# Up-projection weights loaded as every fourth row, with the normed rows, scale and shift put in that order

## The chip, the cores and the metric

The kernel runs on all 8 cores of one Trainium2 chip, each with 64 of the 512 tokens and with its own copy of every weight read from HBM. There is no exchange between the cores. The metric is device time in microseconds of the slowest core. Before the change it is 854.59 us, the median of 3 runs (853.8 to 859.06).

## The reference

One layer: latent attention, then an MLP with squared ReLU. Both are wrapped in RMS norms with a learned gain, and in a shift, a scale and a gate that come from a conditioning vector through a large matrix (`ada_w`, 2 x 2048 x 6144). The half that matters here:

```python
def sublayer(x, c_act, w_ada, b_ada, g_pre, g_post, fn):
    shift, scale, gate = jnp.split(c_act @ w_ada + b_ada, 3, axis=-1)
    h = rmsnorm(x, g_pre) * (1 + scale[:, None, :]) + shift[:, None, :]
    return x + gate[:, None, :] * rmsnorm(fn(h), g_post)

def squared_relu_mlp(h, w_up, w_down):
    return jnp.square(jax.nn.relu(h @ w_up)) @ w_down      # 2048 -> 8192 -> 2048, all float32
```

## The kernel before

**The stream of weights.** All weights are cut into units of 128 partitions x 8 KB (1 MB). They pass through one ring of 14 buffers, `raw`, in an order fixed ahead (`ORDER`, from `stream_order`): `ada` units for shift, scale and gate, then the attention weights (`cq`, `ckv`, `uq`, `uk`, `uv`, `wo`) with `ada` units strewn in, then the MLP in 16 chunks of 512 hidden columns, four `up` and four `dn` units for each (`STEPS`), with two `ada` units after each of the first steps. SyncE issues one DMA for each unit (L348). Before issuing unit u it waits until the readers of unit u-14, which had the same buffer, are through (`read`, L343), and, from the first `uq` unit on, until unit u-3 has landed (`filled`, L345, `FLYING` = 3). So three transfers are in flight at a time.

**Who reads a unit.** Products in full float32 cost TensorE several passes, so most MLP units are split into a high and a low float32r part: ScalarE copies the high part (`hi`, L541), VectorE subtracts it from the weight (`lo`, L858), and TensorE multiplies both (L1167, L1168). An `up` unit with i % 4 == 2 isn't split; TensorE reads it straight from `raw` (L1185). `ada` units are summed by VectorE, scaled by an entry of the activated conditioning vector (L678), and TensorE adds the partitions up (`col_sum`, L948) into columns: entry 128 k + p of shift, scale or gate stands in partition p, column k of `vec`.

**Layout of the MLP's units.** An `up` unit is laid out on the host (`tiles(w, 4)`, L1304): chunk c, unit i, partition p holds rows 512 i + 128 k + p (k = 0 to 3) of its 512 columns, as one run of 8 KB. In HBM the 128 runs of a unit follow one another. A `dn` unit is read by `source` (L233) otherwise: the four units of a chunk are seen as 512 runs of 8 KB, and partition p of unit i gets run 4 p + i. So a `dn` transfer reads 128 runs of 8 KB that are 32 KB apart, and the four of a chunk together cover the same 4 MB. The order of the hidden values that this asks for is got by reading `up_rows` at a step of four (`tiled_by_four`, L1196).

**From attention to MLP.** After the last `wo` matmul ScalarE takes the mean squares of the mixer's rows (L552, L554), VectorE applies the gate and the norm and adds the residual (L833 to L842) into `res`, columns of `scale` and `gain` follow (L844, L845), and the second norm is applied into `x2n` (64 rows x 2048, L852). TensorE turns `x2n` into 16 tiles of 128 x 64 (L1161). VectorE multiplies by the gain and adds the shift (L865, L867), and `h2` is split into high and low (L566, L870). Then the first `up` product can start. VectorE does `lo(("up", 0))` between L852 and L865. The buffers of the ring fill meanwhile.

Of the kernel before, what the change touches and what calls it, by code (L numbers as in the profile page):

```python
# [26 lines left out]
ALU = mybir.AluOpType  # L27
# [3 lines left out]
P = 128  # L31
CORES = 8
D = 2048
KT = D // P
TOK = 512
OWN = TOK // CORES
# [16 lines left out]
GATE1, SHIFT2, SCALE2, GATE2 = (32, 48, 64, 80)  # L53
# [4 lines left out]
C_PRE = C_C + KT  # L58
# [90 lines left out]
def trunk(nc, xt, x_own, pos, mask, params, kv_gain, units, out):  # L149
    ctx = ExitStack()  # L150

    def sb(name, shape, dt=F32):
        return ctx.enter_context(nc.sbuf_tensor(name, shape, dt))

    def sem(name):
        return ctx.enter_context(nc.semaphore(name))
# [19 lines left out]
    wide = sb("wide", [P, 512])  # L176
    mask_u = sb("mask_u", [P, P], F32R)
    ident = sb("ident", [P, P])
# [3 lines left out]
    pcol = sb("pcol", [P, N_PC])  # L182
    vec = sb("vec", [P, 8 * ACCS])
    gain = sb("gain", [P, 2, KT])
    gcol = sb("gcol", [P, KT])
    csil = sb("csil", [P, 2, KT])
    stat = sb("stat", [P, 64])
    ps = ctx.enter_context(nc.psum_tensor("ps", [P, 8, 512], F32))

# [23 lines left out]
    res, gate = (area[i][0:OWN, :] for i in (1, 3))  # L213
# [5 lines left out]
    x2n = area[2][0:OWN, :]  # L219
# [5 lines left out]
    blocks = [slice(n * 512, (n + 1) * 512) for n in range(4)]  # L225
# [7 lines left out]
    def source(x):  # L233

        kind, i = x
        if kind == "dn":
            return units[kind][4 * (i // 4):4 * (i // 4) + 4].rearrange("u p n -> (u p) n").rearrange("(p u) n -> u p n", u=4)[i % 4]
        return units[kind][i]

# [16 lines left out]
    def parts_of(x):  # L256

        slot = PART[x] % SPLIT
        return split[:, slot, 0, :], split[:, slot, 1, :]

    def tiled_by_four(v):

        return v.rearrange("p (m k) -> p k m", k=4)

    def tiled(v, n):
# [25 lines left out]
    r_sq, r_sum, r_sd, xn2_done, h2_ps, h2_mod, h2_hi, h2_lo = (sem(n) for n in (  # L291
        "r_sq", "r_sum", "r_sd", "xn2_done", "h2_ps", "h2_mod", "h2_hi", "h2_lo"))
    up_out, ut_ps, relu_done, sqr_done, hid_hi, hid_lo = (sem(n) for n in (
        "up_out", "ut_ps", "relu_done", "sqr_done", "hid_hi", "hid_lo"))
    res_up, sq_fold, c_spread, late_ps = sem("res_up"), sem("sq_fold"), sem("c_spread"), sem("late_ps")
    out_done, out_put = sem("out_done"), sem("out_put")

    def filled(eng, x):

        u = AT[x]  # L300
        eng.wait_ge(raw_full[u % RAW], 16 * (u // RAW + 1))
        return raw[:, u % RAW, :]
# [90 lines left out]
    def _(act):  # L393
# [143 lines left out]
        def hi(x):  # L537
            n = PART[x]
            src = filled(act, x)
            used(act, SPLITS[n - SPLIT] if n >= SPLIT else ("uv", 3))  # L540
            A(parts_of(x)[0], src, ACT.Copy).then_inc(hi_done, 1)  # L541
# [47 lines left out]
        def piece_hi_of(x, n):  # L589

            src = filled(act, x)
            used(act, SPLITS[PART[x] - SPLIT])
            A(parts_of(x)[0][:, blocks[n]], src[:, blocks[n]], ACT.Copy).then_inc(piece_hi, 1)
# [39 lines left out]
    def _(dve):  # L633
        own = [0]
        V = nc.vector

        def link(op_):

            own[0] += 1
            op_.then_inc(dve_own, 1)  # L640
            dve.wait_ge(dve_own, own[0])

        V.memset(eps_col, EPS)
        V.memset(ones[:], 1.0).then_inc(ones_done, 1)
        dve.wait_ge(pos_full, 16)
# [104 lines left out]
        for t in range(TT):  # L750
            V.scalar_tensor_tensor(out=ckv[:, t, :], in0=ps[:, t, :], scalar=stat[:, 8 + t:9 + t], in1=kv_row,
                                   op0=ALU.mult, op1=ALU.mult).then_inc(kv_mul, 1)
# [10 lines left out]
        for i in (4, 5):  # L763
            used(dve, ("uq", i))
            v = ps[:, (5, 7)[i % 2], :].rearrange("p (a i q) -> p a i q", a=4, i=2)[:, :, 0, :]
# [4 lines left out]
            op_ = V.tensor_tensor(pair_sin[64:128, a], v[0:64], sin[64:128], ALU.mult)  # L770
# [3 lines left out]
        for r in range(4):  # L774
            rows, cols = slice(32 * r, 32 * r + 32), slice(OWN * (r % 2), OWN * (r % 2) + OWN)
# [46 lines left out]
        for q in range(1, 4):  # L822
# [4 lines left out]
                               in1=pcol[:, C_PRE + KT:C_PRE + KT + 8], op0=ALU.add, op1=ALU.mult)  # L827
        ada(80 - done[0])

        for n in range(4):  # L830
            dve.wait_ge(y_sq, n + 1)
            dve.wait_ge(gate_out, n + 1)
            V.tensor_tensor(y[:, blocks[n]], ps[0:OWN, n, :], gate[:, blocks[n]], ALU.mult).then_inc(y_gate, 1)  # L833
        dve.wait_ge(y_sq, 4)
        V.reduce_sum(stat[0:OWN, 28:29], stat[0:OWN, 24:28], AX_X).then_inc(y_sum, 1)
        dve.wait_ge(y_sd, 1)
        link(V.reciprocal(stat[0:OWN, 30:31], stat[0:OWN, 29:30]))
# [3 lines left out]
        for n in range(4):  # L841
            V.scalar_tensor_tensor(out=res[:, blocks[n]], in0=y[:, blocks[n]], scalar=y_inv, in1=res[:, blocks[n]],  # L842
                                   op0=ALU.mult, op1=ALU.add).then_inc(res_done, 1)
        columns(9)  # L844
        V.scalar_tensor_tensor(out=gain[:, 1, 8:16], in0=vec[:, SCALE2 + 8:SCALE2 + 16], scalar=1.0,  # L845
                               in1=pcol[:, C_PRE + KT + 8:C_PRE + 2 * KT], op0=ALU.add, op1=ALU.mult)
        dve.wait_ge(r_sq, 4)
        V.reduce_sum(stat[0:OWN, 48:49], stat[0:OWN, 44:48], AX_X).then_inc(r_sum, 1)
        dve.wait_ge(r_sd, 1)
        link(V.reciprocal(stat[0:OWN, 50:51], stat[0:OWN, 49:50]))  # L850
        for n in range(4):
            V.tensor_scalar(x2n[:, blocks[n]], res[:, blocks[n]], stat[0:OWN, 50:51], None, ALU.mult).then_inc(xn2_done, 1)  # L852

        def lo(x):
            src = filled(dve, x)
            dve.wait_ge(hi_done, PART[x] + 1)
            high, low = parts_of(x)
            V.tensor_tensor(low, src, high.bitcast(F32), ALU.subtract).then_inc(lo_done, 1)  # L858

        lo(("up", 0))  # L860
        dve.wait_ge(res_done, 4)
        for g in (0, 1):
            dve.wait_ge(h2_ps, g + 1)
            v = h2_f[:, 8 * g:8 * g + 8, :]
            link(V.tensor_tensor(v, ps[:, g, :].rearrange("p (k q) -> p k q", k=8),  # L865
                                 gain[:, 1, 8 * g:8 * g + 8].unsqueeze(2).broadcast_to([P, 8, OWN]), ALU.mult))
            V.tensor_tensor(v, v, vec[:, SHIFT2 + 8 * g:SHIFT2 + 8 * g + 8].unsqueeze(2).broadcast_to([P, 8, OWN]),  # L867
                            ALU.add).then_inc(h2_mod, 1)
            dve.wait_ge(h2_hi, g + 1)
            V.tensor_tensor(h2[:, 8 * g:8 * g + 8, 1, :], v, h2[:, 8 * g:8 * g + 8, 0, :].bitcast(F32),  # L870
                            ALU.subtract).then_inc(h2_lo, 1)
# [22 lines left out]
        for step in STEPS[1:]:  # L894
            kind, c = step
# [21 lines left out]
        for n in range(4):  # L917
# [10 lines left out]
                               op0=ALU.mult, op1=ALU.add).then_inc(out_done, 1)  # L928
        dve.wait_ge(y_gate, 5)
        for q in (0, 1):  # L930
# [3 lines left out]
                                        op0=ALU.mult, op1=ALU.mult))  # L934
# [4 lines left out]
    def _(pe):  # L939
        M = nc.tensor.matmul  # L940
# [33 lines left out]
        for k in range(KT):  # L974
            op_ = nc.tensor.transpose(ps[0:OWN, 2 + k // 4, k % 4 * P:(k % 4 + 1) * P], feat[:, k, 0:OWN], ident[:])
# [8 lines left out]
        for j in range(4):  # L984
# [3 lines left out]
            for i in range(4):  # L988
                k = 4 * j + i
                first, last = k == 0, k == KT - 1  # L990
                pe.wait_ge(h_mod, k + 1)
                op_ = M(ps[0:OWN, 5, :], feat[:, k, 0:OWN], w_q[:, i, :], start=first, stop=last)
                if i == 3:
                    op_.then_inc(unit_used, 1)
                for t in range(TT):
                    op_ = M(ps[:, t, :], feat[:, k, t * P:(t + 1) * P], w_kv[:, i, :], start=first, stop=last)  # L996
# [9 lines left out]
        for rc in range(LT):  # L1006
            op_ = nc.tensor.transpose(ps[:, 7, rc * OWN:(rc + 1) * OWN], cq_rows[:, rc * P:(rc + 1) * P], ident[0:OWN, 0:OWN])
# [4 lines left out]
        for i in range(6):  # L1012
# [3 lines left out]
            for m in range(4):  # L1016
                for k in range(LT):
                    op_ = M(ps[:, (5, 7)[i % 2], m * P:(m + 1) * P], w[:, k, m * P:(m + 1) * P], cq_mv[:, k, :],
                            start=k == 0, stop=k == LT - 1)
            op_.then_inc(unit_used, 1)  # L1020
            if i == 3:
                pe.wait_ge(kv_mul, TT)
                for rc in range(LT):
                    for t in range(TT):
                        op_ = nc.tensor.transpose(ps[:, rc, t * P:(t + 1) * P], ckv[:, t, rc * P:(rc + 1) * P], ident[:])
# [4 lines left out]
        for h in range(HEADS):  # L1030
            i, n = divmod(h, 4)
# [7 lines left out]
            for rc in range(LT):  # L1039
                op_ = M(ps[:, (5, 7)[h % 2], rc * P:(rc + 1) * P], w[:, n, rc * P:(rc + 1) * P], q_rows[:, c:c + P],  # L1040
                        start=True, stop=True)
# [113 lines left out]
        col_sum(9)  # L1155


        pe.wait_ge(xn2_done, 4)
        for g in (0, 1):
            for k in range(8 * g, 8 * g + 8):  # L1160
                op_ = nc.tensor.transpose(ps[:, g, (k % 8) * OWN:(k % 8 + 1) * OWN], x2n[:, k * P:(k + 1) * P], ident[0:OWN, 0:OWN])  # L1161
# [61 lines left out]
        for step in STEPS[1:]:  # L1223
            kind, c = step
# [47 lines left out]
        for h in (0, 1):  # L1272
            pe.wait_ge(y_sq, 5 + h)
            op_ = M(ps[:, 0, 0:1], fold[:], stat[:, 32 + h:33 + h], start=h == 0, stop=h == 1)
# [11 lines left out]
def build_program(bacc):  # L1286
    nc = bacc.Bacc("TRN2", target_bir_lowering=False, num_devices=CORES, dynamic_dma_scratch_size=1024)

    def inp(name, shape, dt=F32):
        return nc.dram_tensor(name, shape, dt, kind="ExternalInput").ap()  # L1290

    xt, x_own = inp("xt", (P, KT, TOK)), inp("x_own", (OWN, D))
    pos, mask = inp("pos", (1, TOK), I32), inp("mask", (1, TOK))
    params, kv_gain = inp("params", (P, N_PC)), inp("kv_gain", (1, LORA))
    units = {kind: inp(f"w_{kind}", (n, P, 1024 if kind == "rope" else UNIT)) for kind, n in KINDS.items()}
    out = nc.dram_tensor("out", (OWN, D), F32, kind="ExternalOutput").ap()
    trunk(nc, xt, x_own, pos, mask, params, kv_gain, units, out)
    return nc
# [75 lines left out]
```

## Time and profile before

| | |
|---|---|
| runs | 854.59 us median of 3 (853.8 to 859.06) |
| the profiled execution | 859.03 us, of which the slowest core's span is 856.5 us |
| spans of the 8 cores | 842.2 to 856.5 us (core 5 is the slowest, core 4 has 852.6 us, core 0 853.1 us, core 7 847.0 us) |
| bytes moved | 280.53 MB, 328 GB/s over the span |
| busy on the slowest core | TensorE 713.3 us (83%), VectorE 560.2 us (65%), ScalarE 319.9 us (37%) |
| chain that ended last | DMA 55%, TensorE 32%, VectorE 7%, ScalarE 3% |

The span is the time from the first to the last instruction on one core. Rows below are of the slowest core, 5, unless their group names another.

### The profile page before, as it was taken

The numbers are of one execution on the slowest core, as the hardware profiler recorded it, in microseconds if no ns is written. First come the engines' busy times: TensorE is split into PE (matmuls) and PEld (weight loads), VectorE is DVE, ScalarE is ACT, GpSimd is POOL, SyncE is SP. The second block draws the span as 40 slices with busy tenths as digits, with TensorE's granted clock in tenths as the row PEclk, the third lists the DMA queues.
The fourth block names the chain that finished last, engine by engine and source line by source line (L and its number), as shares of the span: only waits on it lengthen the run. The fifth ranks groups of instructions, "written<-read, shape, count | busy, mean of one in ns | idle before, by whom it ended". The sixth has DMA issues, their size and how long they took to land.

```text
span 856.5 us, 7139 instructions; the slowest of 8 cores (842.2 to 856.5 us)
## 1 busy us (share of the span) xinstructions
PE 713.3 (83%) x2588; PEld 441.8 (52%) x2588; DVE 560.2 (65%) x471; ACT 319.9 (37%) x335; POOL 5.0 (1%) x18
## 2 busy tenths in 40 slices
PE   5977986988799999999587977677878787888887
PEld 2733333378657674533355655544556554555564
DVE  3766767666477583524678779776666776766675
ACT  2440011031211120000546544445556665555663
POOL 1000000000000000000000000000000000000000
PEclk9868888899997888787679889998999999999989
DMA  9999999999999999999999999999999999999997
GB/s 274 338 338 336 331 335 343 303 319 318 324 323 328 329 334 324 333 334 336 329 340 334 336 328 330 337 324 341 338 335 332 335 332 336 330 331 321 327 331 254
DMA packets 39256, 280.53 MB, mean 328 GB/s; under 512 B 4403, under 2 KB 4787, under 8 KB 5302
## 3 DMA queue, kind: packets, MB, share of 16 engines
q1 hardware_dynamic: 38832, 279.72, 98.5%
q8 instruction: 20, 0.33, 0.1%
q10 hardware_dynamic: 390, 0.36, 0.1%
q14 instruction: 14, 0.11, 0.1%
HBM read 279.54 MB, written 0.52 MB: 327 GB/s over the span
## 4 chain that ended last, share of the span: by engine, by line
DMA 55%; PE 32%; DVE 7%; ACT 3%; issue 2%; SPq 1%; ACTq 0%; DVEq 0%
DMA raw<-w_dn 18%; DMA raw<-w_up 18%; DMA raw<-w_ada 12%; PE ps L1114 8%; DMA raw<-w_ckv 4%; PE ps L1078 4%; PE ps L1055 4%; DVE split L858 3%; DVE acc L678 2%; PE ps L1091 2%; DMA raw<-w_uk 2%; PE ps L1167 2%; PE ps L996 2%; PE ps L970 2%; PE ps L1168 2%
## 5 line engine op out<-in xcount | busy, mean ns | idle before, releaser
L858 DVE TENSOR_TENSOR split<-raw,split 128x2048 fp32r<-128x2048 f32 x111 | 253.3, 2291 | 113.9 <-ACT split L541 113.8
L541 ACT ACTIVATE split<-raw 128x2048 fp32r<-128x2048 f32 x111 | 211.2, 1911 | 153.0 <-DMA raw<-w_up 78.1
L678 DVE SCALAR_TENSOR_TENSOR acc<-raw,csil,acc 128x1024 f32<-128x1024 f32 x169 | 216.9, 1283 | 56.5 <-DMA raw<-w_ada 50.1
L1167 PE MATMUL ps<-split,small 128*128 128x512 f32 x256 | 106.2, 415 | 34.5 <-DVE split L858 34.3
L1167 PE MATMUL ps<-split,h_parts 128*128 128x512 f32 x192 | 88.6, 461 | 52.2 <-DVE split L858 49.2
L1168 PE MATMUL ps<-split,small 128*128 128x512 f32 x256 | 101.6, 397 | 0.0
L1167 PEld LDWEIGHTS ps<-split,h_parts 128*128 128x128 f32 x192 | 41.4, 216 | 83.6 <-issue 42.0
L1168 PE MATMUL ps<-split,h_parts 128*128 128x512 f32 x192 | 83.4, 434 | 0.0
L1167 PEld LDWEIGHTS ps<-split,small 128*128 128x128 f32 x256 | 48.9, 191 | 59.7 <-issue 51.0
L1114 PE MATMUL ps<-raw,heads 128*64 128x512 f32 x128 | 68.7, 702 | 0.0
L996 PE MATMUL ps<-raw,feat 128*128 128x512 f32 x128 | 64.2, 647 | 0.0
L1185 PE MATMUL ps<-raw,feat 128*64 128x512 f32 x128 | 58.6, 600 | 0.0
L1168 PEld LDWEIGHTS ps<-split,small 128*128 128x128 f32 x256 | 48.9, 191 | 8.9 <-issue 0.2
L996 PEld LDWEIGHTS ps<-raw,feat 128*128 128x128 f32 x128 | 25.0, 206 | 42.1 <-issue 42.1
L1168 PEld LDWEIGHTS ps<-split,h_parts 128*128 128x128 f32 x192 | 41.5, 216 | 8.2
L429 ACT ACTIVATE feat<-feat,vec,gain 128x512 f32<-128x512 f32 x16 | 11.7, 802 | 86.7 <-DVE gain L690 86.7
L1114 PEld LDWEIGHTS ps<-raw,heads 128*64 128x64 f32 x128 | 20.1, 158 | 46.4 <-issue 46.4
L948 PE MATMUL ps<-ones,acc 128*128 128x1 f32 x176 | 26.0, 277 | 14.7 <-DVE acc L678 14.7
L948 PEld LDWEIGHTS ps<-ones,acc 128*128 128x128 f32 x176 | 25.8, 231 | 20.8 <-DVE acc L678 12.5
L687 DVE TENSOR_TENSOR vec<-ps,pcol 128x8 f32<-128x8 f32 x11 | 1.8, 163 | 51.5 <-PE ps L948 51.5
L1078 PE MATMUL ps<-work_p,latent 128*128 128x256 f32 x128 | 34.3, 436 | 0.0
L1185 PEld LDWEIGHTS ps<-raw,feat 128*64 128x64 f32 x128 | 16.3, 138 | 34.2 <-issue 34.2
(176 smaller groups left out, 629.9 us busy)
## 6 DMA issues: line engine op xcount, KB each, us to landing
raw<-w_ada SPq DMA_DIRECT2D x95, 1024.0 KB, 10.0
raw<-w_up SPq DMA_DIRECT2D x64, 1024.0 KB, 9.5
raw<-w_dn SPq DMA_DIRECT2D x64, 1024.0 KB, 9.3
raw<-w_wo SPq DMA_DIRECT2D x16, 1024.0 KB, 9.4
raw<-w_uq SPq DMA_DIRECT2D x6, 1024.0 KB, 9.8
feat<-xt SPq DMA_DIRECT2D x4, 1024.0 KB, 11.5
raw<-w_cq SPq DMA_DIRECT2D x4, 1024.0 KB, 34.2
raw<-w_ckv SPq DMA_DIRECT2D x4, 1024.0 KB, 34.0
```

Of the source, the lines that this page charges most:

```text
L541: A(parts_of(x)[0], src, ACT.Copy).then_inc(hi_done, 1)
L678: op_ = V.scalar_tensor_tensor(out=to, in0=src[:, k], scalar=csil[:, 0, row:row + 1], in1=to, op0=ALU.mult, op1=ALU.add)
L858: V.tensor_tensor(low, src, high.bitcast(F32), ALU.subtract).then_inc(lo_done, 1)
L948: op_ = M(ps[:, sum_bank(a), i:i + 1], acc[:, a % 2, i * P:(i + 1) * P], ones[:, 0:1], start=a > 0, stop=a > 0 or i == 7)
L970: M(ps[:, 7, :], ones[:], sq_ring[:, k % 2, :], start=k == 0, stop=k == KT - 1).then_inc(sq_ps, 1)
L996: op_ = M(ps[:, t, :], feat[:, k, t * P:(t + 1) * P], w_kv[:, i, :], start=first, stop=last)
L1055: M(o, qp[:, k, p * P:(p + 1) * P], ckv_t[:, k, :], start=k == 0, stop=False)
L1078: op_ = M(o, ckv[:, k, rc * P:(rc + 1) * P], p_t[:, k, 256 * g:256 * g + 256], start=k == 0, stop=k == TT - 1)
L1114: op_ = M(ps[0:OWN, n, :], qn[:, h, :], w[:, blocks[n]], start=h == 0, stop=h == HEADS - 1)
L1167: M(o, st, low[:, cols], start=first, stop=False)
L1168: return M(o, st, high[:, cols], start=False, stop=last)
L1185: op_ = M(ps[0:OWN, 2 + c % 2, :], h2_f[:, 4 * i + k, :], w[:, blocks[k]], start=False, stop=False)
```

## The change

`source` reads `up` units as it read `dn` units: partition p of unit j gets run 4 p + j of the chunk's four units. With p = 32 g + m, that run holds the `up` rows 512 g + 128 k + 4 m + j. The activations have to meet it in that order. `x2n` is written in the order (j, k, g, m), a write of which the innermost index steps by 512 elements. Scale (with gain) and shift, which stand by columns, are put in the same order: VectorE builds four selection matrices in `wide` out of `ident` (four copies of 128 x 128), TensorE multiplies each by the 16 columns of gain and of shift (8 matmuls into bank 6), and VectorE copies the wanted blocks out (four copies of 32 partitions x 32 elements) into the new tile `mod`. L865 and L867 read `mod` in place of `gain` and `vec`. Number and size of the DMAs, the order of the stream and all other work stay.

```diff
     def source(x):
         kind, i = x
-        if kind == "dn":
+        if kind in ("dn", "up"):
             return units[kind][4 * (i // 4):4 * (i // 4) + 4].rearrange("u p n -> (u p) n").rearrange("(p u) n -> u p n", u=4)[i % 4]
         return units[kind][i]
...
+    def every_fourth(j):
+        return wide[:, P * j:P * j + P]
+
+    def by_row(v):
+        return v.rearrange("p (j k g m) -> p g k m j", j=4, k=4, g=4)
...
+        def selectors():
+            to = wide[:].rearrange("p (j g m) -> p j g m", j=4, g=4)
+            src = ident[:].rearrange("p (m j) -> p j m", j=4)
+            for g in range(4):
+                V.tensor_copy(to[:, :, g], src).then_inc(select_done, 1)
...
         dve.wait_ge(y_sq, 4)
+        selectors()
         V.reduce_sum(stat[0:OWN, 28:29], stat[0:OWN, 24:28], AX_X).then_inc(y_sum, 1)
...
         V.scalar_tensor_tensor(out=gain[:, 1, 8:16], in0=vec[:, SCALE2 + 8:SCALE2 + 16], scalar=1.0,
-                               in1=pcol[:, C_PRE + KT + 8:C_PRE + 2 * KT], op0=ALU.add, op1=ALU.mult)
+                               in1=pcol[:, C_PRE + KT + 8:C_PRE + 2 * KT], op0=ALU.add, op1=ALU.mult).then_inc(gain_2, 1)
...
         for n in range(4):
-            V.tensor_scalar(x2n[:, blocks[n]], res[:, blocks[n]], stat[0:OWN, 50:51], None, ALU.mult).then_inc(xn2_done, 1)
+            V.tensor_scalar(by_row(x2n)[:, n], res[:, blocks[n]].rearrange("p (k m j) -> p k m j", k=4, m=32), stat[0:OWN, 50:51], None, ALU.mult).then_inc(xn2_done, 1)
...
         lo(("up", 0))
+        dve.wait_ge(mod_turned, 1)
+        turned = ps[:, 6, 0:8 * KT].rearrange("p (j s kk) -> p s j kk", j=4, s=2)
+        for g in range(4):
+            rows = slice(32 * g, 32 * g + 32)
+            V.tensor_copy(mod[rows].rearrange("p s (j k) -> p s j k", j=4), turned[rows, :, :, 4 * g:4 * g + 4]).then_inc(mod_done, 1)
+        dve.wait_ge(mod_done, 4)
...
-                                 gain[:, 1, 8 * g:8 * g + 8].unsqueeze(2).broadcast_to([P, 8, OWN]), ALU.mult))
-            V.tensor_tensor(v, v, vec[:, SHIFT2 + 8 * g:SHIFT2 + 8 * g + 8].unsqueeze(2).broadcast_to([P, 8, OWN]),
+                                 mod[:, 0, 8 * g:8 * g + 8].unsqueeze(2).broadcast_to([P, 8, OWN]), ALU.mult))
+            V.tensor_tensor(v, v, mod[:, 1, 8 * g:8 * g + 8].unsqueeze(2).broadcast_to([P, 8, OWN]),
...
         col_sum(9)
+        pe.wait_ge(select_done, 4)
+        pe.wait_ge(gain_2, 1)
+        for j in range(4):
+            for s, v in enumerate((gain[:, 1, :], vec[:, SHIFT2:SHIFT2 + KT])):
+                op_ = M(ps[:, 6, (2 * j + s) * KT:(2 * j + s + 1) * KT], every_fourth(j), v, start=True, stop=True)
+        op_.then_inc(mod_turned, 1)
         pe.wait_ge(xn2_done, 4)
```

## Rows read from the trace of the kernel before

**Rows 1.** The page: busy tenths of the DMA engines in 40 slices

```profile
DMA  9999999999999999999999999999999999999997
```

**Rows 2.** What SyncE waited for, 385 to 840 us: total, times, longest

```profile
SPq L301 <- DMA raw<-w_dn: 180.7, 64, 4.0
SPq L301 <- DMA raw<-w_up: 176.4, 64, 3.6
...
SPq L348 <- DVE split L858: 1.2, 5, 0.3
```

**Rows 3.** DMA issues, cores 5 and 0 alike: median us from issue to landing

```profile
raw<-w_up SPq DMA_DIRECT2D x64, 1024.0 KB, 9.5
raw<-w_dn SPq DMA_DIRECT2D x64, 1024.0 KB, 9.3
```

**Rows 4.** The same view, core 4, whose `up` line is that of rows 3

```profile
raw<-w_dn SPq DMA_DIRECT2D x64, 1024.0 KB, 9.2
```

**Rows 5.** The same view, core 7, whose `dn` line is that of rows 3

```profile
raw<-w_up SPq DMA_DIRECT2D x64, 1024.0 KB, 9.2
```

**Rows 6.** Timeline of SyncE, core 5, longest runs of a kind: start, us, issues

```profile
769.55 23.29 SPq L348 DMA_DIRECT2D raw<-w_up  x8
795.51 34.70 SPq L348 DMA_DIRECT2D raw<-w_dn  x12
832.83 0.33 SPq L348 DMA_DIRECT2D raw<-w_ada  x1
```

**Rows 7.** The same view, core 0

```profile
767.18 22.25 SPq L348 DMA_DIRECT2D raw<-w_up  x8
792.38 33.86 SPq L348 DMA_DIRECT2D raw<-w_dn  x12
```

**Rows 8.** The same view, core 7

```profile
761.02 22.32 SPq L348 DMA_DIRECT2D raw<-w_up  x8
785.70 34.58 SPq L348 DMA_DIRECT2D raw<-w_dn  x12
```

**Rows 9.** Timeline between attention and MLP, core 5: start us, us, work

```profile
411.75 1.95 PE L948 MATMUL ps<-ones,acc 128*128 128x1 f32 x16
...
412.55 1.28 ACT L554 ACT_TABLE_LOAD   x1
...
413.18 0.14 DVE L835 TENSOR_REDUCE stat<-stat 64x1 f32<-64x4 f32 x1
...
417.28 0.16 DVE L845 SCALAR_TENSOR_TENSOR gain<-vec,pcol 128x8 f32<-128x8 f32 x1
...
419.12 1.67 DVE L852 TENSOR_SCALAR feat<-feat,stat 64x512 f32<-64x512 f32 x4
420.71 2.28 DVE L858 TENSOR_TENSOR split<-raw,split 128x2048 fp32r<-128x2048 f32 x1
...
420.85 1.97 PE L1161 MATMUL ps<-ident,feat 64*128 64x64 f32 x16 [7.16 <-DVE feat L852]
```

**Rows 10.** VectorE groups by form, core 5: busy us, mean ns of one

```profile
L842 DVE SCALAR_TENSOR_TENSOR feat<-feat,stat 64x512 f32<-64x512 f32 x4 | 2.7, 737 | 0.0
...
L898 DVE COPY gcol<-pcol 128x8 f32<-128x8 f32 x1 | 0.2, 165 | 0.0
```

**Rows 11.** Timeline, core 5: last read of `up` unit 2's buffer, its next issue

```profile
434.39 3.91 PE L1185 MATMUL ps<-raw,feat 128*64 128x512 f32 x8
...
441.31 9.78 SPq L348 DMA_DIRECT2D raw<-w_up  x4
```

**Rows 12.** The same timeline, core 4

```profile
434.84 4.01 PE L1185 MATMUL ps<-raw,feat 128*64 128x512 f32 x8
...
439.46 4.26 SPq L348 DMA_DIRECT2D raw<-w_up  x2
```

More of the change, by code:

```diff
@@ L186, in trunk @@
     csil = sb("csil", [P, 2, KT])
+    mod = sb("mod", [P, 2, KT])
     stat = sb("stat", [P, 64])
@@ L295, in trunk @@
     res_up, sq_fold, c_spread, late_ps = sem("res_up"), sem("sq_fold"), sem("c_spread"), sem("late_ps")
+    select_done = sem("select_done")
+    gain_2, mod_turned, mod_done = sem("gain_2"), sem("mod_turned"), sem("mod_done")
     out_done, out_put = sem("out_done"), sem("out_put")
```

## The prediction

> **What bounds the kernel.** I read the page first. The DMA engines are at nine tenths or more in 39 of 40 slices [rows 1], while TensorE is busy for 83% of the span; no engine is as full as the DMA. The next view is what SyncE waits for, as SyncE issues every weight. In the MLP (385 to 840 us) it waits 180.7 us for `dn` landings and 176.4 us for `up` landings, once for each of the 64 units of either kind, and only 1.2 us for VectorE to free a buffer [rows 2]. So the stream sets the pace: a unit is issued when the one three places ahead has landed, and no compute is late enough to hold it. The MLP ends a fixed tail after its last unit lands. The question is therefore what one `up` transfer costs in the stream, and whether the work added between attention and MLP makes a buffer free too late.
>
> **Term 1: the pitch of the 64 `up` transfers.** The trace already holds both patterns beside each other, in the same order, with three in flight: `up` reads 1 MB in one piece, `dn` reads 128 runs of 8 KB, 32 KB apart. I price one by the other, in two ways.
>
> First, the median from issue to landing. On core 5 it is 9.5 us for `up` and 9.3 us for `dn`, and the same on core 0 [rows 3]; on core 4 it is 9.5 and 9.2 us [rows 3, 4], on core 7 9.2 and 9.3 us [rows 3, 5]. Over the eight cores (cores 0, 4, 5 and 7 are shown) the means are 9.39 and 9.25 us. With three in flight a transfer's share of the stream is a third of that, so the difference is 0.14 / 3 = 0.046 us for a unit, and 64 x 0.046 = 2.9 us.
>
> Second, the two long runs of one kind near the end, where neighbours are of the same kind too. On core 5 eight `up` issues take 23.29 us, twelve `dn` issues 34.70 us [rows 6]. One issue by itself takes 0.33 us (the third row), so there are 7 intervals in 22.96 us, 3.28 us each, and 11 intervals in 34.37 us, 3.12 us each. Core 0 has 3.13 and 3.05 us [rows 7], core 7 3.14 and 3.11 us [rows 8]. The means over the eight cores are 3.166 and 3.093 us: 0.073 us for a unit, 64 x 0.073 = 4.7 us.
>
> Both say that a `dn` transfer is a little cheaper. Some of the first three intervals of each run still belong to landings of the other kind, and both differences are small beside the spread, so I take the middle: -3.8 us. The bounds: core 5's own long runs give -0.155 x 64 = -9.9 us; core 7's medians give +0.1 / 3 x 64 = +2.1 us. Whether the two patterns in turn cost or gain something in themselves no row shows; I put it at nothing, inside these bounds.
>
> The Trainium skill, DMA: Bandwidth & Descriptors, "Latency and other measured facts", speaks against the change: tiles whose rows lie at a large power-of-two pitch load more slowly, 207 GB/s at 512 KiB beside 214 for a padded pitch. Taken over to 32 KB as an estimate, that would be 3.4% more for each `up` unit, some +7 us. The medians of `dn` at this pitch don't show it: on seven of eight cores they point the other way.
>
> **Term 2: work added between attention and MLP.** It moves the moment at which the first `up` product starts.
> - Four selector copies, 128 x 128 each, ahead of L835. A copy of 128x8 takes 165 ns [rows 10]; by this case's rates for 512 elements (0.74 us for L842) 128 elements can't cost more than 0.3 us. I take 0.2, 0.8 in all (0.66 to 1.2). They start at 413.2 us. ScalarE's square root behind L835 can't start before its table is loaded, at 413.83 us [rows 9], which hides 0.5 us. Left: 0.35 us (0.2 to 0.7).
> - Eight matmuls of 16 columns behind `gain_2`. The same number with one column takes 1.95 us (L948, 16 records for 8 products) [rows 9]. They can start when L845 ends, 417.44 us, and are through by 419.4, ahead of the last write of `x2n` at 420.8 us, for which TensorE waits idle. Cost nothing; without that cover 2 us. What is queued behind them on TensorE are the transposes L1161, which start no later for it.
> - Four writes of `x2n` with an innermost step of 2 KB. They take 1.67 us now, 0.42 us apart. If the strided write loses the faster rate of one-source operations, they cost like L842 of the same shape, 737 ns each and 2.73 us in all: +1.1 us (0 to 1.1). I take 1.1.
> - Four copies of 32 x 32 out of PSUM, behind `lo` of `up` 0, which ends at 423.0 us, just after the transposes (422.8) [rows 9]. Each like the 165 ns copy, and a wait on their semaphore: +0.7 us, all on the path to L865.
>
> Sum: 0.35 + 0 + 1.1 + 0.7 = 2.1 us, bounds 0.9 and 2.5 us. VectorE's later `lo` and `ada` work, ScalarE's high parts and TensorE all start that much later. Who waits for them is SyncE, for a free buffer. The tightest place is the buffer of `up` unit 2, which TensorE reads straight out of the ring: on core 5 the read ends at 438.30 us and the buffer's next issue is at 441.31 us, a margin of 3.0 us [rows 11]. A shift of 2.1 us leaves 0.9 us. So the cost is nothing on core 5. On core 4 the read ends at 438.85 us and the issue is at 439.46 us, 0.6 us [rows 12]: there one issue comes up to 1.5 us late, with two other transfers still in flight, on a core whose span is 852.6 us, 3.9 us below the slowest. I take 0; bounds 0 and +2.5 us (all of the shift, with the ring's cover gone). Behind this place the margin grows, as compute is faster than the stream, and the shift is made up before the tail. The tail's own work isn't touched.
>
> **The sum.** -3.8 + 0 = -3.8 us. The profiled execution would go from 859.0 to 855.2 us. It lies 4.4 us above the median of the runs, 854.6 us, so for the median I forecast 850.8 us.
>
> **Rivals.**
> 1. *The patterns cost the same* and the differences are those of place and chance: no more than -1 to +1 us, 854.6 us. For it: the difference is 1.5 to 2% of one transfer and core 7 has it the other way; DMA engines are full in either part. Against it: seven cores of eight agree in either reading.
> 2. *The pitch costs when nothing else is in flight.* Now `dn` units share the stream with units read in one piece; afterwards nearly all MLP traffic is at the pitch. It would cost at least what core 7's medians give, +2.1 us: 856.7 us. Against it: in the twelve `dn` units in a row no core is slower than 3.14 us. This is the way in which the rule of DMA: Bandwidth & Descriptors in the Trainium skill would come out.
> 3. *The ring runs dry of free buffers* (slower). If the shift is over 3.0 us, `up` unit 8 is issued late on core 5, and the stream has a gap there, once: a shift of 5 us would give +2 us beside no gain from the pitch, 856.6 us. It decides from 3.0 us with its sign alone, and from some 6.8 us on it takes up the whole gain. The bound of 2.5 us speaks against it; a strided write much dearer than L842 would speak for it.
> 4. *A larger gain*, as core 5's own long runs have it: -9.9 us, 844.7 us. Against it: it is the largest of eight cores, and the mean is half.
>
> That the pattern isn't changed is no rival: the same expression that gives `dn` its pitch serves `up`.
>
> **How the numbers follow.** The forecast (-1 to -7.5 us) gets 0.60, rival 1 0.22, rival 2 0.08, rival 3 0.04, rival 4 0.06. The likeliest gives 850.8 us. Below, the range takes in most of the way to rival 4, 846.0 us; above it takes in rivals 1 to 3 as priced, 857.5 us, to which the spread of the runs also reaches. A change of 1%, 8.5 us, is about what a measurement here can tell from none. Only rival 4 gets there below 846.0 us, and I give it 0.06; over 863.1 us needs rival 2 several times its price, 0.02; within 1% 0.92.
>
> **What would show it.** Medians from issue to landing of `up` at or below those of `dn`, and the run of eight `up` near 3.10 us an interval, would show term 1 right; 3.17 or more shows it wrong. L852 near 2.7 us, the start of L865 at some 2.1 us after 422.9 us, and SyncE's waits for buffers still some 1 to 3 us in all, show term 2. The prediction is wrong if the last `dn` issue of core 5, now at 829.9 us (795.51 + 34.70 - 0.33), doesn't come some 3 us earlier, or if SyncE waits for TensorE at `up` unit 8.

## The result and the profile after

The changed kernel takes 851.51 us, the median of 22 runs (849.24 to 855.82), beside 854.57 us of 22 runs of the kernel before. The ratio is 0.9963, with a 95% interval of 0.9953 to 0.9973: 3.2 us faster (2.3 to 4.0 us). The forecast was -3.8 us and 850.8 us. The profiled execution took 852.73 us; its slowest core is now core 7.

The page after, span and the DMA's busy tenths, beside [rows 1]:

```profile
span 850.9 us, 7180 instructions; the slowest of 8 cores (846.0 to 850.9 us)
...
DMA  8999999999999999999999999999999999999997
...
HBM read 279.54 MB, written 0.52 MB: 329 GB/s over the span
```

The same bytes pass in less time; the DMA is as full as it was. What SyncE waited for on core 7 from 385 to 840 us, total, times and longest, the view of [rows 2]:

```profile
SPq L312 <- DMA raw<-w_dn: 178.1, 64, 3.8
SPq L312 <- DMA raw<-w_up: 172.0, 64, 3.4
...
SPq L359 <- PE ps L1199: 1.5, 6, 0.3
SPq L359 <- DVE split L877: 1.0, 3, 0.4
```

SyncE still waits for landings, and for compute only in crumbs. The median from issue to landing on core 7, the view of [rows 3 to 5]:

```profile
raw<-w_up SPq DMA_DIRECT2D x64, 1024.0 KB, 9.2
raw<-w_dn SPq DMA_DIRECT2D x64, 1024.0 KB, 9.3
```

Over the eight cores the mean of these medians was 9.39 us for `up` and 9.25 us for `dn`; it is 9.21 and 9.28 us now. Only the kind whose pattern was changed got cheaper. A third of 0.18 us, 64 times, is 3.8 us.

Now the MLP's stretch, from the first `up` issue to the last `dn` issue. The timeline of SyncE on core 5 before begins it with this row, and [rows 6] end it at 829.9 us:

```profile
391.16 3.26 SPq L348 DMA_DIRECT2D raw<-w_up  x2
```

On core 7 after, the first and the last run of issues in it:

```profile
390.57 9.79 SPq L359 DMA_DIRECT2D raw<-w_up  x4
...
790.18 34.72 SPq L359 DMA_DIRECT2D raw<-w_dn  x12
```

The last issue is at 790.18 + 34.72 - 0.33 = 824.6 us. The stretch takes 434.0 us where it took 438.7. Worked out so for all cores, it was 433.7 to 438.7 us with a mean of 436.5, and is 432.8 to 434.8 us with a mean of 433.8: 2.7 us less in the mean, 3.9 us less on the core where it is longest. The stretch ahead of it starts no earlier (mean 386.6 us before, 387.2 us after) and the rest of the span behind it takes 27.0 us in both. So in these two profiled executions the difference lies in the MLP's stream. They are single executions, and one core's span differs by several us from one to the next; over all executions the mean of the eight cores' spans is 847.1 us with the change and 849.3 us for the kernel before (its 35 executions in the first comparison), 2.2 us less.

What was added between attention and MLP, on core 7 after, beside [rows 9]:

```profile
412.97 1.28 ACT L565 ACT_TABLE_LOAD   x1
412.99 0.68 DVE L851 TENSOR_TENSOR feat<-ps,feat 64x512 f32<-64x512 f32 x1 [0.37 <-ACT wide L563]
413.60 0.80 DVE L659 COPY wide<-ident 128x128 f32<-128x128 f32 x4
414.31 0.15 DVE L854 TENSOR_REDUCE stat<-stat 64x1 f32<-64x4 f32 x1
414.50 0.30 ACT L565 ACTIVATE stat<-stat 64x1 f32<-64x1 f32 x1 [0.24 <-DVE stat L854]
...
418.23 0.58 PE L1187 MATMUL ps<-gain,wide 128*128 128x16 f32 x2 [3.77 <-DVE gain L864]
...
419.78 2.40 DVE L871 TENSOR_SCALAR feat<-feat,stat 64x512 f32<-64x512 f32 x4
...
421.21 0.59 PE L1187 MATMUL ps<-vec,wide 128*128 128x16 f32 x2
422.00 2.28 DVE L877 TENSOR_TENSOR split<-raw,split 128x2048 fp32r<-128x2048 f32 x1
...
424.19 0.84 DVE L884 COPY mod<-ps 32x32 f32<-32x32 f32 x4
...
425.06 0.69 DVE L890 TENSOR_TENSOR feat<-ps,mod 128x512 f32<-128x512 f32 x1
```

From the end of the last gated block (L851, 413.67 us) to the first use of `mod` (L890, 425.06 us) it takes 11.39 us. Before, from the end of L833 (413.25 us) to L865 (422.92 us), it took 9.67 us. The shift is 1.7 us. The four selector copies cost 0.80 us, of which the table load hides most: the square root starts 0.83 us behind L851 where it started 0.60 us behind L833. The four strided writes take 2.40 us where they took 1.67, the copies into `mod` 0.84 us. The eight matmuls (two records each) take 3.6 us (418.23 to 421.80) and are through 0.4 us before the transposes may start.

Does a buffer come free too late? The view of [rows 11], on core 7 after:

```profile
436.31 4.42 PE L1216 MATMUL ps<-raw,feat 128*64 128x512 f32 x8
440.76 4.01 SPq L359 DMA_DIRECT2D raw<-w_up  x2
```

The read of `up` unit 2's buffer ends at 440.73 us and `up` unit 8 is issued at 440.76, as soon as it may. By the landing three units ahead it could have gone 0.1 us earlier; on core 6 SyncE's longest wait for such a read is 0.6 us. The margin of 3.0 us that core 5 had before isn't there on this core. Counted from the end of the last gated block, the read ends after 27.1 us here and after 25.1 us on core 5 before: 1.7 us of that are the shift, 0.3 us are slower work. The landing comes after 27.0 us here and 28.1 us there, as the stream is further ahead on this core; that took the last 1.1 us. The granted clock has a part in the slower work: the same eight records take 4.42 us here against 3.91 us there. The busy times of 425 to 445 us, core 7 after first and core 5 before second, with the granted clock, the DMA's share and GB/s at the end:

```profile
425.00:445.00 20.00, 15.25 (x38) 9.03 (x38) 13.01 (x13) 4.97 (x5) 0.00 (x0) 0.64 1.00 336
```

```profile
425.00:445.00 20.00, 15.55 (x40) 9.45 (x40) 13.70 (x11) 7.00 (x7) 0.00 (x0) 0.75 1.00 334
```

A mean of 0.64 is time spent partly at 1.2 and partly at 2.4 GHz, with more of it at 1.2 GHz than where the mean is 0.75. The margin is just used up, and the DMA engines stay at a share of 1.00 in that stretch.

### The profile page after: what moved, and what is told of

Same layout as the page of the kernel before. It is cut to its first block, busy times and chain, and to the rows that moved or that the text cites. A ratio compares the mean times of both kernels' runs of the same rounds, so it can differ in the third digit from the quotient of the medians.

```text
span 850.9 us, 7180 instructions; the slowest of 8 cores (846.0 to 850.9 us)
## 1 busy us (share of the span) xinstructions
PE 727.2 (85%) x2604; PEld 454.3 (53%) x2604; DVE 561.4 (66%) x479; ACT 320.3 (38%) x335; POOL 5.0 (1%) x18
## 4 chain that ended last, share of the span: by engine, by line
DMA 48%; PE 38%; DVE 8%; ACT 3%; issue 2%; DVEq 0%; SPq 0%; ACTq 0%
DMA raw<-w_up 17%; DMA raw<-w_ada 16%; DMA raw<-w_dn 10%; PE ps L1139 8%; DVE split L877 5%; PE ps L1080 4%; PE ps L1103 4%; PE ps L1198 3%; PE ps L1216 3%; PE ps L1199 3%; DMA raw<-w_uq 2%; ACT split L552 2%; PE ps L1116 2%; DVE acc L696 2%; DMA raw<-w_uk 2%; PE ps L995 2%
## 5 line engine op out<-in xcount | busy, mean ns | idle before, releaser
L1198 PE MATMUL ps<-split,h_parts 128*128 128x512 f32 x192 | 90.1, 469 | 42.9 <-DVE split L877 39.2
L1199 PE MATMUL ps<-split,h_parts 128*128 128x512 f32 x192 | 85.1, 443 | 0.0
L1198 PEld LDWEIGHTS ps<-split,h_parts 128*128 128x128 f32 x192 | 42.5, 222 | 74.5 <-issue 37.9
L1216 PE MATMUL ps<-raw,feat 128*64 128x512 f32 x128 | 61.5, 625 | 0.0
L1199 PEld LDWEIGHTS ps<-split,h_parts 128*128 128x128 f32 x192 | 42.8, 223 | 8.5
L1080 PE MATMUL ps<-latent,work_q 128*128 128x512 f32 x64 | 35.0, 699 | 0.0
```

Source lines behind the costliest of these rows:

```text
L1080: M(o, qp[:, k, p * P:(p + 1) * P], ckv_t[:, k, :], start=k == 0, stop=False)
L1198: M(o, st, low[:, cols], start=first, stop=False)
L1199: return M(o, st, high[:, cols], start=False, stop=last)
L1216: op_ = M(ps[0:OWN, 2 + c % 2, :], h2_f[:, 4 * i + k, :], w[:, blocks[k]], start=False, stop=False)
```

## The experiments

The theory: a unit read as 128 runs 32 KB apart is read a little faster than one read in one piece, whichever unit it is, and the work that the order asks for is hidden by the ring. The kernels were compared in three sets of runs, each against its own runs of the kernel before, which took 853.88, 842.91 and 840.90 us in them. Only ratios are compared between sets.

### The first comparison: which part of the change does it

**The pitch alone** (`e1_pitch_only`), on the kernel before:

```diff
-        if kind == "dn":
+        if kind in ("dn", "up"):
```

> The kernel before with the pitch of the up units alone: rows, scale and shift stay in the old order, so the activations meet the wrong weight rows and the output is not the reference's; the work is otherwise that of before. Theory (the pitch makes an up transfer cheaper, the added work is hidden): the whole gain, ratio to before 0.995 to 0.997, median from issue to landing of up 9.2 us as in the changed kernel. Rival (the gain comes from the moved start of the MLP or from another state of the buffers, not from the pitch): ratio 1.000.

Measured: 851.78 us, ratio 0.9969 (0.9950 to 0.9987). The whole gain, within the interval, without any of the added work. The medians on its slowest core, 1, which by itself can't show it, as they are rounded to 0.1 us and differ from core to core:

```profile
raw<-w_up SPq DMA_DIRECT2D x64, 1024.0 KB, 9.3
raw<-w_dn SPq DMA_DIRECT2D x64, 1024.0 KB, 9.2
```

Over the eight cores the mean of `up` is 9.24 us, that of `dn` 9.26 us. The mean of the MLP's stretch is 434.6 us, against 433.8 us with the full change.

**The added work alone** (`e2_reorder_only`), on the changed kernel:

```diff
-        if kind in ("dn", "up"):
+        if kind == "dn":
```

> The changed kernel with up units read in one piece again, all the added reordering work kept (so the activations are in the wrong order for the weights). Theory: the added 1.7 us between attention and MLP is hidden by the ring, ratio to before 0.999 to 1.001, median of up 9.4 us. Rival (the added work costs and the pitch gains more than is seen): ratio 1.001 to 1.003.

Measured: 854.42 us, ratio 1.0008 (0.9990 to 1.0026). The `up` medians are back at 9.36 us in the mean. The added work costs nothing that shows, at most 2.2 us by the upper bound. The mean of the MLP's stretch is 434.8 us here, hardly more than the 434.6 us of `e1_pitch_only`, though `up` is read in one piece. So the stretch of a single execution doesn't tell these two kernels apart, and the case for the pitch rests on the times and on the medians. On one core, 6, it does hold SyncE once; the wait over the MLP, and the read and issue of that buffer:

```profile
SPq L359 <- PE ps L1216: 2.2, 1, 2.2
```

```profile
430.85 3.65 PE L1216 MATMUL ps<-raw,feat 128*64 128x512 f32 x8
434.53 6.99 SPq L359 DMA_DIRECT2D raw<-w_up  x4
```

That core has the shortest span of the eight all the same, 842.9 us. One wait of 2.2 us, with two other transfers still in flight, doesn't show in it.

**No pitch anywhere** (`e3_none_pitched`), on the kernel before. It undoes for `dn` what the change does for `up`, and tells a property of the transfer from one of the mixture:

```diff
-        if kind == "dn":
+        if kind == "none":
```

> The kernel before with dn units read in one piece too, so that no transfer is at a pitch (the hidden rows then meet the wrong down rows). Theory (a property of one transfer, whichever unit it is): dn becomes as dear as up was, 9.25 to 9.4 us, and the time goes up by as much as the change took off, ratio 1.003 to 1.005. Rival (the gain comes from all MLP traffic having one pattern, from no longer changing between two): ratio 0.996 to 0.998, as in the changed kernel.

Measured: 857.0 us, ratio 1.0033 (1.0016 to 1.0051). The medians on its slowest core, 0:

```profile
raw<-w_up SPq DMA_DIRECT2D x64, 1024.0 KB, 9.4
raw<-w_dn SPq DMA_DIRECT2D x64, 1024.0 KB, 9.4
```

All traffic has one pattern here too, and it is the slowest of the set, so it isn't the change between two patterns that costs. With none, one (`dn`) and both kinds at the pitch the kernel takes 857.0, 853.88 and 851.78 us, that is 3.1 and 2.1 us for 64 units each. The mean of the MLP's stretch is 438.1 us with none.

**Nearly everything at the pitch** (`e4_all_pitched`), on the changed kernel:

```diff
-        if kind in ("dn", "up"):
+        if kind in ("dn", "up", "ada", "cq", "ckv", "uk", "uv", "wo"):
```

> The changed kernel with ada, cq, ckv, uk, uv and wo units read at the pitch too (only uq and the rotary unit stay in one piece); these products then use permuted rows and the output is not the reference's. Theory: another 0.04 us for each of some 60 more units issued with three in flight, 2 to 3 us, and less for the early ones, which wait in a deep queue: ratio to before 0.992 to 0.995. Rival (the gain is special to the MLP): ratio 0.996 to 0.997, as the changed kernel.

Measured: 848.74 us, ratio 0.9942 (0.9926 to 0.9958), as the theory has it. In its profile the MLP's stretch has a mean of 434.8 us, no shorter than with the change or with the pitch alone, but it begins at 383.7 us in the mean where it began at 387.2 us after the change and at 386.2 us in `e1_pitch_only`. The five kernels that read the units ahead of the MLP in one piece (before, after, `e1` to `e3`) begin it at 385.7 to 387.2 us. The further gain lies ahead of the MLP, where the units were that now are at the pitch.

The mean of the eight cores' spans, taken over all executions, varies less than the time of the slowest core and says the same more sharply (the standard error of each mean is 0.2 or 0.3 us):

| kernel | read at 32 KB | added work | mean span, us |
|---|---|---|---|
| `e3_none_pitched` | none | no | 851.2 |
| before | `dn` | no | 849.3 |
| `e2_reorder_only` | `dn` | yes | 849.2 |
| `e1_pitch_only` | `dn`, `up` | no | 847.1 |
| after | `dn`, `up` | yes | 847.1 |
| `e4_all_pitched` | nearly all | yes | 845.5 |

Each kind of 64 units put at the pitch takes off 1.9 or 2.2 us, and the added work nothing that shows. The time, which goes by the slowest core, gains somewhat more than the mean of the cores does, as the slowest core now lies 2.6 us above that mean, not 3.0 us.

### The second comparison: other pitches, and more in flight

**16 KB and 128 KB** (`e5_pitch16`, `e6_pitch128`), on the changed kernel, here with 2; the other has 16:

```diff
-            return units[kind][4 * (i // 4):4 * (i // 4) + 4].rearrange("u p n -> (u p) n").rearrange("(p u) n -> u p n", u=4)[i % 4]
+            return units[kind][2 * (i // 2):2 * (i // 2) + 2].rearrange("u p n -> (u p) n").rearrange("(p u) n -> u p n", u=2)[i % 2]
```

> The changed kernel with up and dn units at a pitch of 16 KB: each of two units reads every second run of their 2 MB (rows of weights and activations no longer match). Theory (what helps is that the runs of a transfer lie apart, more so the farther): between the pitches, ratio to before 0.997 to 1.002, medians of up and dn 9.25 to 9.35 us. Rival (any step off one piece does it): ratio 0.996, as the changed kernel.

> The changed kernel with up and dn units at a pitch of 128 KB, every sixteenth run of 16 MB (weights and activations no longer match). Theory (the wider the spread, the better, or the gain has its full size at 32 KB already): ratio to before 0.993 to 0.997. Rival (a power-of-two pitch starts to cost, as a rule of the Trainium skill, DMA: Bandwidth & Descriptors, has it for far larger pitches): medians of up and dn over 9.4 us and ratio over 1.000.

Measured: 844.07 us, ratio 1.0016 (0.9996 to 1.0036), and 843.67 us, ratio 1.0010 (0.9987 to 1.0033). For 16 KB that is within what the theory gave. For 128 KB it is not, and it isn't the rival either, for its medians are 9.1 to 9.2 us for `up` and 9.2 to 9.3 us for `dn`. The kernel before took 842.91 us here, 11 us less than in the first set, and the changed kernel was not among them; so these two decided nothing by themselves and were run again below.

**Five transfers in flight**, on the kernel before (`e8_before_fly5`) and on the changed one (`e9_after_fly5`):

```diff
-FLYING = 3
+FLYING = 5
```

> The kernel before with five transfers in flight instead of three (up in one piece, dn at the pitch). Theory (pieces cost because the sixteen engines end a transfer unevenly and stand idle with too little queued): most of the gain comes without the pitch, ratio to before 0.995 to 0.998. Rival (the reads themselves are slower at HBM): ratio 0.999 to 1.001.

> The changed kernel with five transfers in flight. If the cost is one of too little queued, it comes out near the kernel before with five, both at 0.995 to 0.997 of before. If the reads in one piece are themselves slower, it stays 0.003 to 0.004 below the kernel before with five.

Measured: 844.96 us, ratio 1.0016 (1.0000 to 1.0033), and 843.51 us, ratio 1.0019 (0.9990 to 1.0048). More in flight gains nothing, and both expectations of a ratio under 1 missed. It doesn't follow that the queue is never short with three, for five in flight bring waits of their own: SyncE now waits for TensorE to free buffers. On core 0 of `e8_before_fly5`, 385 to 840 us:

```profile
SPq L348 <- PE ps L1185: 9.7, 2, 5.9
```

Six of its eight cores have such waits, of 5.4 to 16.1 us in all. The medians speak more plainly against idle time for want of queued work: `up` takes 15.51 us and `dn` 15.31 us there in the mean, a fifth of the difference is 0.04 us for a unit, as much as with three in flight, and with the change both take 15.3 us. Whether the pitch still gains time with five in flight the ratios don't tell. The mean of the eight cores' spans is 840.6 us before and 839.5 us with the change, 1.0 us less with a standard error of 0.4 us, which speaks for a gain.

### The third comparison: the changed kernel beside the other pitches

> The changed kernel itself, beside the pitch variants on one chip. The theory so far (reads in one piece are slower at three in flight, by some 0.05 us a unit) expects ratio 0.996 to 0.997 to before on any chip. Rival (the gain belongs to the chips on which the kernel before takes some 854 us; on one that runs it in 843 us it is gone): ratio 0.999 to 1.002 if the kernel before takes under 845 us here.

The changed kernel itself: 838.98 us, ratio 0.9982 (0.9973 to 0.9991). Both expectations missed. The gain is there, clear of no change, but it is half of what it was: 1.5 us. The kernel before took 840.90 us beside it. The mean spans say 835.9 against 836.9 us, 1.0 us where the first set had 2.2. That the chip makes the difference isn't shown either: the record has the same chip number, 7, for the first and the third set and another, 11, for the second. In the traces of the changed kernel the whole stream is faster here than in the first set: the MLP begins at 379.3 us in the mean against 387.2, its stretch is 429.1 us against 433.8 and the medians of `up` are 9.09 against 9.21 us, at a granted clock that is no higher (0.90 against 0.91 in the mean of the cores).

> Up and dn units at a pitch of 128 KB, beside the changed kernel (weights and activations no longer match). Theory: the gain has its full size at 32 KB, so ratio to before as the changed kernel's, within 0.001. Rival (wider pitches cost): above the changed kernel's by 0.002 or more.

> Up and dn units at a pitch of 16 KB, beside the changed kernel (weights and activations no longer match). Theory: between the kernel with nothing at a pitch and the changed one, ratio to before 0.999 to 1.003. Rival (any step off one piece does it): as the changed kernel's.

128 KB: 840.76 us, ratio 1.0005 (0.9993 to 1.0016). 16 KB: 841.37 us, ratio 1.0013 (1.0003 to 1.0024). Beside the changed kernel these are 0.0023 and 0.0031 more, so for 128 KB the rival is borne out, wider isn't better, and 16 KB is as the theory had it. The mean spans are 837.7 and 837.8 us, 0.8 and 0.9 us above the kernel before. The stretch of the MLP on the slowest core of each, first and last run of issues, 32 KB first, then 128 KB, then 16 KB:

```profile
380.64 9.36 SPq L359 DMA_DIRECT2D raw<-w_up  x4
...
775.24 35.86 SPq L359 DMA_DIRECT2D raw<-w_dn  x12
```

```profile
383.19 9.78 SPq L359 DMA_DIRECT2D raw<-w_up  x4
...
779.59 35.02 SPq L359 DMA_DIRECT2D raw<-w_dn  x12
```

```profile
384.00 10.35 SPq L359 DMA_DIRECT2D raw<-w_up  x4
...
781.48 35.09 SPq L359 DMA_DIRECT2D raw<-w_dn  x12
```

From the first to the last issue that is 430.1, 431.1 and 432.2 us; the means over eight cores are 429.1, 430.9 and 432.1 us. The order is the same in the profiles as in the times, in the same 128 units. All three differ from one another in the two kinds at once; the kernel before has one kind at 32 KB and one in one piece.

**The conditioning matrix too** (`e10_ada_too`), a version meant to beat the changed one. The `ada` units are read at the pitch and the conditioning vector is laid out to match:

```diff
-        if kind in ("dn", "up"):
+        if kind in ("dn", "up", "ada"):
...
-        + [as_columns(v) for v in (c[0], norm_pre[0], norm_post[0], mla_q_norm[0])]
+        + [as_columns(v) for v in (c[0].reshape(2, 4, 2, 32, 4).transpose(0, 4, 2, 1, 3).reshape(-1), norm_pre[0], norm_post[0], mla_q_norm[0])]
```

> The changed kernel with the ada units at the pitch of 32 KB too; the conditioning vector is laid out in that order on the host, so nothing is added on the chip. Some 58 ada units are issued with three in flight, or in part so; at 0.03 to 0.05 us each that is 1 to 3 us, ratio to before 0.993 to 0.996. Rival (only what is issued in long runs of one kind profits, or the early deep queue hides it): ratio as the changed kernel's.

Measured: 839.37 us, ratio 0.9992 (0.9977 to 1.0006), against 0.9982 for the changed kernel. It misses the forecast of 0.993 to 0.996 and is no gain over the changed kernel, as the rival had it. Its MLP begins at 379.6 us in the mean, the changed kernel's at 379.3 us. So what `e4_all_pitched` gained ahead of the MLP doesn't come back with the `ada` units alone. Whether it came from the attention's units, or is there only when the kernel before takes some 854 us, wasn't tried.

## Why the prediction was right

**What bounds the kernel.** Borne out. The compute may lose 1.7 us and the time doesn't move (`e2_reorder_only`); a change in how 64 transfers are read shows in the time (`e1_pitch_only`, `e3_none_pitched`).

**Term 1, the pitch.** The forecast was -3.8 us, between 2.9 us by the medians and 4.7 us by the long runs. Measured are -3.2 us for the kernel and -2.7 us for the MLP's stretch in the mean. The first reading was the good one: it said that `up` would fall to the level of `dn`, and it fell there, with `dn` unchanged. The second reading was too weak for its use. After the change both long runs have the same pattern, and still the eight `up` give 3.08 us an interval and the twelve `dn` 3.14 us in the mean over the cores, a difference of 0.06 us the other way. With `e1_pitch_only`, where the patterns are alike too, it is 3.15 us for both, and with `e3_none_pitched` 3.16 and 3.14 us. So the 0.073 us that I read before was as large as what place and chance make of it, and it pulled the middle of the two readings away from the first. That the size fits is luck in part as well: the same change was worth 1.5 us (0.8 to 2.3) in the third set, and no term of the forecast asks in which conditions it is measured.

**Term 2, the added work.** The shift was forecast at 2.1 us and is 1.7 us. The strided writes were put at L842's cost, 737 ns each and +1.1 us in all. One did take that, 744 ns in the mean against 475 ns before, but the four follow one another more closely than the four of L842 and took 2.40 us, +0.7 us. The square root was put at +0.35 us and started 0.2 us later; the copies were put at 0.7 us and took 0.84. The matmuls were taken for 2 us by those with one column and took 3.6 us; the cover was 3.4 us of forecast idle time, less than that, and only because `x2n` came later too did 0.4 us of it remain. That cost nothing but was closer than the text said. What it had wrong is the granted clock. The row of one column that it took as its price was work right behind other matmuls, at 1.00 (2.4 GHz). The new matmuls follow 3.8 us in which TensorE was idle, and ran at 0.50 (1.2 GHz). Core 5 before, then core 7 after, with the granted clock third from the end:

```profile
411.70:413.75 2.05, 1.99 (x17) 1.86 (x16) 1.43 (x3) 1.88 (x3) 0.00 (x0) 1.00 0.91 312
```

```profile
418.20:421.85 3.65, 3.57 (x16) 3.49 (x16) 2.37 (x6) 2.95 (x6) 0.00 (x0) 0.50 0.98 325
```

The same one-column matmuls earlier on core 5 before, at 0.50, take as long as those of 16 columns; the last row has their clock:

```profile
80.61 3.57 PE L948 MATMUL ps<-ones,acc 128*128 128x1 f32 x16 [4.35 <-DVE acc L678]
```

```profile
80.60:84.20 3.60, 3.57 (x16) 3.49 (x16) 0.00 (x0) 0.00 (x0) 0.00 (x0) 0.50 1.03 346
```

The cost of the whole was forecast at nothing: `e2_reorder_only` has 1.0008 (0.9990 to 1.0026).

**Two of its signs were badly chosen.** The text said that SyncE waiting for TensorE at `up` unit 8 would show the prediction wrong. It does so on cores 6 and 7, by 0.6 and 0.1 us, and the time came out as forecast. The text also contradicted itself there, as it expected an issue up to 1.5 us late on core 4. It read the margin of two cores, 3.0 and 0.6 us, which differ by more than the shift, and still took it for fixed from one execution to the next. On core 7 after, more than a third of the lost margin is that the stream was further ahead.

The other sign was the last `dn` issue of core 5, which should come some 3 us earlier than 829.9 us. After the change:

```profile
785.60 34.56 SPq L359 DMA_DIRECT2D raw<-w_dn  x12
```

That is 819.8 us, 10.1 us earlier, so the sign is met, but by far more than the change is worth: of the eight cores, six come 0.6 to 10.1 us earlier and two 4.6 and 7.1 us later. Only the mean, 2.1 us earlier, tells anything.

**The rivals.** That the patterns cost the same is refuted by `e1_pitch_only` and `e3_none_pitched`. That the pitch costs once nearly all is at it is refuted by the unchanged `dn` medians and by `e4_all_pitched`. That the ring runs dry is seen for a moment, with no price that shows. The larger gain of core 5's own long runs, 9.9 us, is ruled out by the interval of 2.3 to 4.0 us.

**The rule on pitches.** The Trainium skill, DMA: Bandwidth & Descriptors, "Latency and other measured facts", has copies slow down at row pitches that are large powers of two, with rates for 512 KiB and more. The estimate that takes its 512 KiB rate over to 32 KB gives some +7 us; at 32 KB the runs show a gain. At 128 KB there is a loss of 0.2% beside 32 KB and none against the kernel before, far from the +3.4% for each transfer in that estimate.

**What stays open** is why 32 KB is the best of the layouts tried, with one piece, 16 KB and 128 KB behind it, and why the gain is 3.2 us where the kernel takes 854 us and 1.5 us where it takes 841 us. The runs show that it lies in how the units are read, and no more. With the pitch a second thing changes that no run separates from it: at 32 KB up to three transfers in flight are of the four that lie interleaved in the same 4 MB, at 16 KB only two units lie so, in 2 MB, and at 128 KB sixteen do, in 16 MB.

## What to carry to other kernels

Where a kernel waits for its weights nearly all the time and two kinds of transfer of the same size run beside each other in it, the trace already holds a first price for a change from the one kind to the other: read the medians from issue to landing of both on all cores, divide by the number in flight, and multiply by the count. Don't read it from one run of issues at one place, which carries the place with it. Before taking a price from a row, see which clock it was granted: a matmul behind an idle stretch cost nearly twice what the same one cost behind other matmuls. And read a margin between a buffer's last read and its next issue on every core; it differed from core to core by more than the work added here.

## What the runs showed of the hardware

- The order in which 1 MB is gathered from HBM changes its cost though every run is 8 KB long: some 9.4 us from issue to landing in one piece and 9.2 to 9.3 us at 32 KB, with three in flight. On all 128 MLP units the two make 857.0 against 851.78 us.
- The best pitch isn't the widest: 0.9982 at 32 KB, 1.0005 at 128 KB, 1.0013 at 16 KB against the kernel before, in one set of runs.
- The same kernel takes 853.88, 842.91 and 840.90 us in three sets of runs. The differences between the first and the others are several times what this change is worth, so only ratios within one set of runs tell anything.
- Five transfers in flight instead of three are no faster, 1.0016 (1.0000 to 1.0033), in a ring of 14 buffers in which SyncE then waits 5.4 to 16.1 us for buffers on six of eight cores.
- A write of 64 x 512 float32 with an innermost step of 2 KB took 744 ns where the contiguous one took 475 ns, as long as the 737 ns of the two-operand L842. Four in a row took 2.40 us, against 1.67 and 2.73 us.
- Eight full float32 matmuls with weights of 128 x 128 took 3.57 us at a granted clock of 0.50 both with 1 column and with 16, and with 1 column 1.95 us at 1.00. The clock made the difference, and 15 more columns next to none.
